# Fused decoder layer on eight cores: one bias load per head, LayerNorm rows spread by TensorE, one more gather slot, dots in place, and the first two K units with their x in two 8 KB-row loads

**Profile.** How to read it: one execution, slowest core, us unless ns; L and a number is a source line. 1 busy time by engine, 2 the same in 40 slices (tenths; PEclk the granted TensorE clock), 3 DMA queues, 4 the chain that set the end, 5 groups by cost and what they waited for, 6 DMA issues and landing times.

```text
span 719.8 us, 5870 instructions; the slowest of 8 cores (711.3 to 719.8 us)
## 1 busy us (share of the span) xinstructions
PE 511.7 (71%) x2142; PEld 256.2 (36%) x2142; DVE 368.8 (51%) x670; ACT 139.2 (19%) x247; POOL 145.9 (20%) x150
## 2 busy tenths in 40 slices
PE   7889989999999999718655454656555555554554
PEld 6667646678477845203111010111111111111112
DVE  3675879997411012545565846734444444443444
ACT  4565453425322210301010100100000000000001
POOL 1001000020000000235233432433332233333300
PEclk9999999999999999959956665565656566555567
DMA  8999998769999999999999999999999999999992
GB/s 226 318 331 294 320 325 283 206 164 275 325 340 336 335 321 338 333 336 339 329 331 337 336 334 333 331 337 338 337 336 332 333 334 341 331 341 326 336 342 81
DMA packets 33789, 225.36 MB, mean 313 GB/s; under 512 B 3928, under 2 KB 4952, under 8 KB 7392
## 3 DMA queue, kind: packets, MB, share of 16 engines
q0 software_dynamic: 18432, 134.23, 55.0%
q1 hardware_dynamic: 12912, 84.15, 35.9%
q10 hardware_dynamic: 2416, 6.61, 3.9%
HBM read 224.43 MB, written 0.54 MB: 313 GB/s over the span
## 4 chain that ended last, share of the span: by engine, by line
DMA 51%; PE 33%; DVE 6%; issue 5%; POOL 2%; ACT 1%; SPq 0%; DVEq 0%; ACTq 0%
DMA raw<-peer_u,idx 42%; PE psum L822 6%; PE psum L884 6%; PE psum L835 6%; DMA raw<-weights 5%; PE psum L923 4%; DMA raw<-peer_v,idx 3%; PE psum L848 3%; POOL raw L496 2%; PE psum L907 2%; PE psum L858 2%; DVE junk L1419 1%; PE psum L964 1%; PE psum L974 1%; DVE raw_low L1136 1%
## 5 line engine op out<-in xcount | busy, mean ns | idle before, releaser
L1096 PE MATMUL psum<-raw,spread 128*64 128x512 f32 x512 | 202.1, 933 | 165.7 <-DMA raw<-peer_v,idx 153.4
L1419 DVE SCALAR_TENSOR_TENSOR junk<-raw,x 128x2048 f32<-128x2048 f32 x64 | 146.6, 2291 | 183.7 <-DMA raw<-peer_u,idx 183.7
L1096 PEld LDWEIGHTS psum<-raw,spread 128*64 128x64 f32 x512 | 48.6, 187 | 317.6 <-DVE spread L1428 183.2
L496 POOL DMA_INDIRECT raw<-peer_u,idx x64 | 60.1, 939 | 351.3 <-DVE junk L1419 222.4
L1136 DVE TENSOR_TENSOR raw_low<-raw,hi 128x1024 fp32r<-128x1024 f32 x55 | 65.2, 1222 | 48.9 <-ACT hi L548 48.9
L797 ACT ACTIVATE gelu<-dots 128x1 f32<-128x1 f32 x64 | 12.5, 202 | 347.9 <-DVE junk L1419 347.8
L496 POOL DMA_INDIRECT raw<-peer_v,idx x64 | 70.5, 1102 | 19.5 <-issue 18.6
L548 ACT ACTIVATE hi<-raw 128x1024 fp32r<-128x1024 f32 x55 | 55.6, 1054 | 47.8 <-DMA raw<-weights 42.1
L822 PE MATMUL psum<-actT,hi 128*128 128x512 f32 x128 | 41.2, 404 | 6.9 <-DVE raw_low L1129 3.6
L480 POOL TENSOR_TENSOR bias_t<-bias_t,pars 128x512 f32<-128x512 f32 x8 | 11.2, 1398 | 169.3 <-DMA bias_t<-bias_rows 169.3
L848 PE MATMUL psum<-hi,actT 128*94 128x512 f32 x128 | 40.0, 394 | 2.6 <-DVE raw_low L1136 2.5
(11 more groups left out here) (184 smaller groups left out, 498.8 us busy)
## 6 DMA issues: line engine op xcount, KB each, us to landing
raw<-weights SPq DMA_DIRECT2D x71, 1024.0 KB, 16.7
raw<-x_loads SPq DMA_DIRECT2D x4, 1024.0 KB, 17.0
x_rest<-x_restT SPq DMA_DIRECT2D x3, 832.0 KB, 17.9
bias_t<-bias_rows ACTq DMA_DIRECT2D x16, 128.0 KB, 7.4
gb<-gb_second ACTq DMA_DIRECT2D x1, 1024.0 KB, 12.0
gb<-gb_first ACTq DMA_DIRECT2D x1, 1024.0 KB, 13.0
keysT<-keys_t ACTq DMA_DIRECT2D x1, 1024.0 KB, 10.9
raw<-peer_u,idx POOLq DMA_INDIRECT x64, 22.4
```

The source lines that it names most:

```text
L496: nc.gpsimd.indirect_dma_start(row_buffer(slots[s]), None, table[0], bass.IndirectOffsetOnAxis(idx[:, j:j + 1], 0)).then_inc(arrived[s], 16)
L1096: last = nc.tensor.matmul(psum[h * OWN:(h + 1) * OWN, ACC[b], :], spread[:, j % SPREADS, :], row_buffer(v_slots[j % len(v_slots)])[:, (2 * ...
L1419: nc.vector.scalar_tensor_tensor(junk[:, :], row_buffer(u_slots[s]), 1.0, x1[:, :], ALU.mult, ALU.mult, accum_out=dots[:, j:j + 1]).then_i ...
```

**Old kernel.**

- time, median of 3 runs: 719.58 us (719.18 to 721.24)
- the profiled execution's own time: 721.68 us
- its span on the core shown (6), first to last instruction: 719.8 us
- spans of the eight cores: 711.3 to 719.8 us
- HBM read / written by the core: 224.43 MB / 0.54 MB, 313 GB/s over the span
- DMA by queue: gathers, SP's loads, ScalarE's loads: 134.23 MB, 84.15 MB, 6.61 MB
- busy: PE, DVE, ACT, POOL: 71%, 51%, 19%, 20% of the span

**Task.**

```python
proj = x @ w_in                      # q1q2 | k1k2 | v | glu columns
A = differential_attention(q, k, v)  # 8 heads, bias by distance, causal
B = swish(LN(causal_conv31(glu)))    # 1024 channels
x = LN(alpha * x + concat(A, B) @ w_out, ln1_g, ln1_b)
# PEER: 8 heads x top 16 of 16384 experts for each token
act = gelu(x . peer_u[e]);  ffn = sum(g * act * peer_v[e])
x = LN(alpha * x + ffn, ln2_g, ln2_b)
```

**Modification.**

- Loads of x and of load 0: two loads `first_rows` of 1 MB with 8 KB rows. The first holds x of channel tiles 0 and 1 (all 512 columns) and the weights of unit 0, the second the weights of unit 1 and x of tiles 2 and 3. They land in `stages`, which lie across the slots 0, 1 and 2; `x_tail` 0 and 1 and `x_rest` 0 and 1 go away, the last three `x_tail` loads become one. GpSimd copies the own columns of tiles 0 to 3 into `x_tail`. Loads 4 and 5 wait for the slots 0 and 2 until the staged x is used.
- Bias: one load of each head (partitions 0 to 63); GpSimd adds the mask twice, once across into partitions 64 to 127 and once in place.
- LayerNorm rows: `gb1`, `gb2` and their loads go away. One 32 KB load brings 16 rows of 512; TensorE spreads them over the tokens into PSUM, those of the first norm in place of the `keep_clock` matmuls, those of the second after the scores; the first norm reads PSUM, the second SBUF after ScalarE has copied at the 25th dot.
- Slots: `gb1` and `junk` leave one more (19, 15 of them for `v`). The dots write their products over the `u` row and no longer wait for the dot before.

```diff
-PART_AT = {("K", 0): 0, ("K", 1): 1, ("G", 2): 2, ("G", 4): 3, ("G", 6): 4, ("K", 2): 2, ("K", 4): 3, ("K", 6): 4}
+TAIL_AT = ("G", 0)
+REST_AT = {("K", 2): 1, ("K", 4): 2, ("K", 6): 3}
+FIRST_SLOT, STAGE_SLOTS = 1, (0, 2)
...
-FREE_AT = ([-1] * RAW_SLOTS + [at("K", 12 + n // 2) for n in range(KEY_SLOTS)]
-           + [at("O", 0)] + [at("O", 3)] * 3 + [at("O", 7)] + [at("K", 14)] * LATE_KEY_SLOTS + [at("X", 7)])
+FREE_AT = ([-1, -3, -1] + [-2] * (RAW_SLOTS - 3) + [at("K", 12 + n // 2) for n in range(KEY_SLOTS)]
+           + [at("O", 0)] + [at("O", 3)] * 3 + [at("O", 7)] + [at("K", 14)] * LATE_KEY_SLOTS + [at("X", 7)] * 2)
...
+                elif s in STAGE_SLOTS:
+                    sp.wait_ge(stage_lo, 2 + UK * STAGE_SLOTS.index(s))
+                    sp.wait_ge(stage_own, STAGE_SLOTS.index(s) + 1)
...
+            for n in range(2):
+                sp.dma_start(stages[n][:, :], first_rows[n]).then_inc(stage_in[n], 16)
...
-                pool.wait_ge(bias_in[h % 2], 32 * (h // 2 + 1))
-                b = bias_t[:, h % 2, :]
-                nc.gpsimd.tensor_tensor(b, b, pad_s, ALU.add).then_inc(bias_ok, 1)
+                pool.wait_ge(bias_in[h % 2], 16 * (h // 2 + 1))
+                b = bias_t[0:OWN, h % 2, :]
+                nc.gpsimd.tensor_tensor(bias_t[OWN:P, h % 2, :], b, pad_s[0:OWN, :], ALU.add).then_inc(bias_ok, 1)
+                pool.wait_ge(bias_ok, 2 * h + 1)
+                nc.gpsimd.tensor_tensor(b, b, pad_s[0:OWN, :], ALU.add).then_inc(bias_ok, 1)
...
+            def stage_own_rows(n):
+                pool.wait_ge(stage_in[n], 16)
+                for kt in range(n * UK, (n + 1) * UK):
+                    last = nc.gpsimd.tensor_copy(x_tail[:, kt, TAIL - OWN:TAIL], stage_x(kt)[:, T - OWN:T])
+                last.then_inc(stage_own, 1)
...
                 if u == 0:
-                    act.wait_ge(first_in[0], 16)
-                    nc.scalar.activation(hi[:, 0, 0, :], unit_raw(0)[:, 0, :], ACT.Copy).then_inc(first_hi, 1)
-                    act.wait_ge(first_in[1], 16)
-                    nc.scalar.activation(hi[:, 0, 1, :], unit_raw(0)[:, 1, :], ACT.Copy).then_inc(unit_hi, 1)
+                    act.wait_ge(stage_in[0], 16)
+                    stage_high([0])
+                    nc.scalar.activation(hi[:, 0, 0, :], stage_w(0)[:, 0, :], ACT.Copy).then_inc(first_hi, 1)
+                    stage_high([1])
+                    nc.scalar.activation(hi[:, 0, 1, :], stage_w(0)[:, 1, :], ACT.Copy).then_inc(unit_hi, 1)
...
-                for m in range(2):
-                    act.dma_start(bias_t[m * OWN:(m + 1) * OWN, h % 2, :],
-                                  bass.AP(bias_rows, h * BV, [[1, OWN], [1, T]])).then_inc(bias_in[h % 2], 16)
+                act.dma_start(bias_t[0:OWN, h % 2, :], bass.AP(bias_rows, h * BV, [[1, OWN], [1, T]])).then_inc(bias_in[h % 2], 16)
...
-                act.dma_start(gb2[:, :, :], gb_second).then_inc(gb2_in, 16)
...
-                act.dma_start(gb1[:, :, :], gb_first).then_inc(gb1_in, 16)
+                act.dma_start(gb_rows_s[:, :], gb_rows).then_inc(gb_in, 16)
...
+                        nc.scalar.activation(gb2[:, part, b * CB:(b + 1) * CB], psum[:, GB2_BANKS[part][b], :], ACT.Copy).then_inc(gb2_ok, 1)
...
+                for h in range(2):
+                    last = nc.tensor.matmul(psum[h * OWN:(h + 1) * OWN, bank, :], row_pick[:, row + h, :], gb_rows_s[:, :], start=True, stop=True)
...
-            then("A", 15, keep_clock, 7, X1_BANKS[3])
+            then("A", 15, first_norm_rows, 0)
             then("A", 15, join_first)
-            then("A", 15, keep_clock, 10, X1_BANKS[3])
+            then("A", 15, first_norm_rows, 1)
...
-                dve.wait_ge(gb1_in, 16)
+                    dve.wait_ge(gb1_ok, 3 + b)
...
-                if j:
-                    dve.wait_ge(dot_ok, j)
-                nc.vector.scalar_tensor_tensor(junk[:, :], row_buffer(u_slots[s]), 1.0, x1[:, :], ALU.mult, ALU.mult,
-                                               accum_out=dots[:, j:j + 1]).then_inc(dot_ok, 1)
+                row = row_buffer(u_slots[s])
+                nc.vector.scalar_tensor_tensor(row, row, 1.0, x1[:, :], ALU.mult, ALU.mult, accum_out=dots[:, j:j + 1]).then_inc(dot_ok, 1)
```

More of the change, by code:

```diff
@@ L170, in window_parts @@
 def window_parts(u, tail, rest):
[L172 to L177, removed]
+    if unit(u) == TAIL_AT:
+        tail(0)
+    if unit(u) in REST_AT:
+        rest(REST_AT[unit(u)])
 class Steps:
@@ L274, in layer @@
              + [MISC, KT_AT, KT_AT + SLOT_BYTES, QBLK, EX]
-             + [ACTT + (KEY_SLOTS + n) * SLOT_BYTES for n in range(LATE_KEY_SLOTS)] + [PT + SLOT_BYTES])
+             + [ACTT + (KEY_SLOTS + n) * SLOT_BYTES for n in range(LATE_KEY_SLOTS)] + [PT, PT + SLOT_BYTES])
     assert MISC + SLOT_BYTES <= PR_END and EX + SLOT_BYTES <= BIAS_END and QBLK + SLOT_BYTES <= CONV_END
@@ L324, in layer, with stage_x, stage_w @@
     u_slots, v_slots = ring[0:1] + ring[2:5], ring[1:2] + ring[5:]
+    assert slot_of[0] == FIRST_SLOT and tuple(slot_of[4:6]) == STAGE_SLOTS
+    stages = [place(f"stage{n}", [P, D], F32, RAW + FIRST_SLOT * SLOT_BYTES + (2 * n - 1) * UK * CB * 4)[0] for n in range(2)]
+    def stage_x(kt):
+        n = kt // UK
+        col = ((n + n + kt % UK) * CB) if n else kt * CB
+        return stages[n][:, col:col + CB]
+    def stage_w(n):
+        return stages[n][:, (1 - n) * UK * CB:(2 - n) * UK * CB].rearrange("p (j c) -> p j c", j=UK)
     def row_buffer(s):
@@ L334, in sem @@
             return ctx.enter_context(nc.semaphore(name))
-        tail_in, rest_in = ([sem(f"{n}_in{i}") for i in range(len(PARTS))] for n in ("tail", "rest"))
+        tail_in, rest_in = sem("tail_in"), [sem(f"rest_in{i}") for i in range(len(PARTS))]
+        stage_in = [sem("stage_in")]
+        stage_hi, stage_lo, stage_own = sem("stage_hi"), sem("stage_lo"), sem("stage_own")
         tail_hi, tail_lo, rest_hi, rest_lo = sem("tail_hi"), sem("tail_lo"), sem("rest_hi"), sem("rest_lo")
-        first_in, first_hi, first_lo = [sem(f"first_in{n}") for n in range(UK)], sem("first_hi"), sem("first_lo")
+        first_hi, first_lo = sem("first_hi"), sem("first_lo")
         raw_in = [sem(f"raw_in{s}") for s in range(ROOMS)]
+        stage_in.append(raw_in[FIRST_SLOT])
         unit_hi = sem("unit_hi")
@@ L534, in _, with stage_high @@
         def _(act):
+            def stage_high(kts):
+                for kt in kts:
+                    nc.scalar.activation(actT[:, kt, 0, :], stage_x(kt), ACT.Copy).then_inc(stage_hi, 1)
             def high(u):
@@ L772, in _ @@
                 if n == 11:
-                    then("X", 7, load_last_norm)
-            then("X", 7, load_first_norm)
+                    then("X", 7, load_norm_rows)
             then("V", 15, head_squares)
@@ L862, in query_unit @@
                 if b == 0 and r == 0:
-                    for i in range(len(PARTS)):
-                        pe.wait_ge(tail_in[i], 16)
+                    pe.wait_ge(tail_in, 16)
+                    pe.wait_ge(stage_own, 2)
                 if r == 0:
@@ L987, in keep_clock, with norm_rows, first_norm_rows, last_norm_rows @@
                     nc.tensor.matmul(psum[:, bank, 0:P], ones[:, :], ones[:, :], start=True, stop=True)
+            def norm_rows(row, bank):
+                for h in range(2):
+                    last = nc.tensor.matmul(psum[h * OWN:(h + 1) * OWN, bank, :], row_pick[:, row + h, :], gb_rows_s[:, :], start=True, stop=True)
+                return last
+            def first_norm_rows(part):
+                pe.wait_ge(gb_in, 16)
+                pe.wait_ge(pick_ok, 1)
+                for b in range(2):
+                    norm_rows(4 * part + 2 * b, GB1_BANKS[part][b]).then_inc(gb1_ok, 1)
+            def last_norm_rows():
+                for part in range(2):
+                    for b in range(2):
+                        norm_rows(8 + 4 * part + 2 * b, GB2_BANKS[part][b]).then_inc(gb2_ps, 1)
             def join_first():
@@ L1610 @@
     shared = {n: np.ascontiguousarray(np.asarray(a)) for n, a in shared.items()}
+    k_first = shared["weights"][0]
     in_maps = []
@@ L1623 @@
                               np.broadcast_to(pad_row, (P, T))], axis=1)
-        own = {"x_tailT": turned[:, :, REST:], "x_restT": turned[:, :, :REST], "x_loads": np.stack([in_slot_order(window[:, n * CB:(n + 1) * CB]) for n in range(D // CB)]),
+        first = [np.concatenate([turned[:, kt, :] for kt in range(2)] + [k_first[:, 0:UK * CB]], axis=1),
+                 np.concatenate([k_first[:, UK * CB:]] + [turned[:, kt, :] for kt in range(2, STAGED)], axis=1)]
+        own = {"first_rows": np.stack(first), "x_tailT": turned[:, :, REST:], "x_restT": turned[:, :, :REST], "x_loads": np.stack([in_slot_order(window[:, n * CB:(n + 1) * CB]) for n in range(D // CB)]),
                "x_own": x[c * OWN:(c + 1) * OWN].reshape(OWN, 2, HALF).transpose(1, 0, 2).reshape(P, HALF), "par": par}
```

112 lines of the change are left out of this document (70 added, 42 removed).

**Estimate beforehand.** The end was taken as set by when the first expert names are known and the weight bytes still queued then; -3.0 - 1.0 + 0.5 - 3.8 = -7.3 us, from 719.58 to 712.3 us, range 707 to 717.5.

**Effect.** Run time went down by 0.73%.

The changed kernel took 715.95 us, median of 6 runs, against 720.41 for the kernel before in 6 runs beside it: a ratio of 0.9927, with an interval of 0.9912 to 0.9943. By the ratio that is 5.2 us less, by the two medians 4.5, where 7.3 were forecast. The profiled execution took 716.33 us; the mean span of its eight cores is 711.8 us, against 716.9 before. In some executions some cores stand at a lower granted clock (0.81 for long stretches on the chips of the first eight experiments): for that, one run of 753.89 us is left out of the ratio and such cores out of the means of those experiments, which name the cores they are over.

The account below looks back on a forecast made before the run.

Parts of the forecast that it names:

- the two places that set the end: When the first expert names are known, and how many bytes of weights are still queued then.
- The spreading itself: TensorE's matmuls spreading the LayerNorm rows in place of matmuls of ones: 0 us, bounds -0.3 to +1.7.
- The bound: Upper end for the spreading, +1.7 us: clock falls behind shorter matmuls, half speed over the first four of W.
- Bias once: Eight of sixteen 128 KB bias loads go; first two heads' loads save DMA before 105 us: -1.0 us (0 to -1.4).
- From 200 us on DMA is full: Reading of the stretches: DMA stays full from 200 us with 18 slots, so another slot only lengthens the queue.
- The masks: Second GpSimd mask per head delays VectorE 1.0 us each, six masks 0 to 6.0 us: +0.5 taken (0 to +4.0).
- the forecast's signs: What would show it right, among them convolution products on VectorE stretched twice per head.
- The start: First 20 us of DMA: two 1 MB loads with 8 KB rows replace small pieces, -3.0 us (+4.3 to -4.5).
- Full clock and a first matmul before 9 us: Sign of a right forecast at TensorE's start, with DMA at about 285 GB/s in the first 20 us.
- LayerNorm rows: 2.06 MB less DMA moves queued weights out from among the gathers: -3.8 us (0 to -5.2).
- Slot and dots: A 19th slot lengthens the queue, 0 (0 to -1 us); dots keep 2.29 us, hidden behind the gathers, 0.
- the gathers start into an idle DMA: Rival: the 2.06 MB end as idle between 290 and 310 us; -3.5 us, 716.1; chance 0.12.

Follow-up runs that it names:

- the first eight experiments: Eight edited or repeated versions of the changed kernel, each timed beside the kernel before; ratios from 0.9942 to 1.0006.
- nine: The kernel before, without an edit, on the chip of the last four runs: ratio 0.9992 to before, mean span 716.0 us.
- ten: The changed kernel, without an edit, on the same chip as nine: 715.57 us, ratio 0.9921 to the kernel before.
- experiments 5 and 6: 5: the changed kernel without an edit, ratio 1.0006 to before. 6: the kernel of experiment 1 (spreading over 128 partitions) again, 0.9965.
- experiments 8 and 11: 8: the kernel of experiment 1 with the bias loaded twice and one mask per head, ratio 0.9959 to before; 11 is eleven.
- eleven: Changed kernel with spreading over 128 partitions, bias loaded twice and one mask per head: 713.05 us, ratio 0.9885 to the kernel before.
- twelve: The kernel of eleven with 18 slots: ratio 0.9897 to the kernel before, mean span 708.3 us.
- experiment 2: Changed kernel with matmuls of ones put back around the spreading and its first group moved behind the attention transposes: ratio 0.9993 to before.
- experiment 7: The kernel of experiment 1 with the old start (x in small pieces, load 0 in two quarters and a half): ratio 0.9974 to before.
- nine to twelve: The kernel before, the changed kernel, eleven, and eleven with 18 slots, on one chip: ratios 0.9992, 0.9921, 0.9885, 0.9897 to before.
- experiments 1 to 4: Experiment 1, experiment 2, experiment 3, and a fourth: changed kernel with 18 slots, old LayerNorm tiles and clock matmuls back, ratio 0.9957 to before.
- experiment 3: The changed kernel with the slot of gb1 taken out again, so 18 slots: ratio 0.9981 to the kernel before.
- experiment 1: The changed kernel with norm rows and picks padded by 112 zero rows, spreading over 128 partitions: ratio 0.9942 to the kernel before.

**Why the prediction was right, and where not.**

The sign and the two places that set the end were right, and the range reached far enough; of the terms, two failed, both to the side of too much gain. Between nine and ten, on one chip, the first norm comes 2.4 us earlier (start, bias and masks, forecast 3.5), the clock takes 2.0 back before the names (forecast 0), and behind the first gather 4.0 come back (forecast 3.8): 4.4 of the 4.5 measured. That the time lies in the range is owed to the range's width as well as to the terms.

- **The spreading itself, 0 us: failed.** It cost 2.0 us from norm to names and 2.7 at the end (experiments 5 and 6). The bound named a fall of the clock and a price, 1.7, which the first eight records of W fill alone (3.68 against 1.94). The reason was another: the bound spoke of shorter matmuls, but over 128 partitions they are as short (1.89 us) and the clock stays; it is the 16 partitions. What failed is the value taken: for "0" only the durations of the matmuls themselves stood, which are nearly right (1.93 for the 1.75 worked out), and what comes behind them was left to the bound.
- **Bias once, -1.0: failed.** The loads of the first two heads did lie in a full stretch, but TensorE's marks do not move with them (experiments 8 and 11). A byte saved ahead of a stretch in which slots, not bytes, are the limit is handed on to that stretch and lost there: at 240 to 250 us. "From 200 us on DMA is full" was read as if it would stay so with fewer bytes.
- **The masks, +0.5: right in size, its price for one mask too high.** From the fourth stretch of K to the first norm it takes 162.4 us with one mask per head (nine, eleven, twelve and the first trace) and 162.4 to 163.0 with two, mean 162.75 of eight profiles (without experiment 2); on the chip of nine and ten the difference is 0.1. The maps' factors before (core 6) and after (core 4) and the masks after, in the view of the tiles (min, median, max ns), then a mask of the timeline with the VectorE instructions beside it, and the next mask:

```profile
L1271 DVE TENSOR_SCALAR jmat<-pair_sum,rsum,sign x8: 314/316/1099, 135.6 to 188.3; 128x64 f32<-128x64 f32 x8
...
L1354 DVE TENSOR_SCALAR jmat<-pair_sum,rsum,sign x8: 314/665/1098, 132.1 to 185.6; 128x64 f32<-128x64 f32 x8
```

```profile
L500 POOL TENSOR_TENSOR bias_t<-bias_t,pars x8: 1284/1490/2668, 59.4 to 174.8; 64x512 f32<-64x512 f32 x8
L502 POOL TENSOR_TENSOR bias_t<-bias_t,pars x8: 1268/1314/2159, 62.2 to 176.2; 64x512 f32<-64x512 f32 x8
```

```profile
130.97 2.17 POOL L500 TENSOR_TENSOR bias_t<-bias_t,pars 64x512 f32<-64x512 f32 x1 [62.17 <-DMA bias_t<-bias_rows]
131.26 0.42 DVE L1289 TENSOR_TENSOR conv_pr<-conv_in,pars 128x256 f32<-128x256 f32 x1
131.60 0.42 DVE L1300 TENSOR_TENSOR conv_y<-conv_pr,conv_y 128x256 f32<-128x256 f32 x1
...
132.13 1.07 DVE L1354 TENSOR_SCALAR jmat<-pair_sum,rsum,sign 128x64 f32<-128x64 f32 x1
...
133.23 1.27 POOL L502 TENSOR_TENSOR bias_t<-bias_t,pars 64x512 f32<-64x512 f32 x1
```

  Half the partitions indeed take the same 1.28. But the convolution instructions that start inside the mask of 130.97 take their usual 0.42, and that mask 2.17: here GpSimd waits for VectorE; the map's factor behind them, at 132.13, then takes 1.07 instead of 0.31. Counted on every core from 125 to 190 us, what VectorE's instructions take above the shortest of their form (where that is over 0.15 us) is 3.3 us in the first trace before and 2.8 in nine, 4.5 and 4.2 in the first trace after and in ten: 1.2 to 1.4 us for six masks more, not 6.0. Most of it lies in map factors; convolution products are not stretched twice per head, as the forecast's signs had it. The Trainium skill says in "SBUF — State Buffer", section "Who interferes with whom", that issue order decides who blocks; these rows agree.
- **The start, -3.0: right in kind, at the upper end in size.** Full clock and a first matmul before 9 us came on the core shown (9.1 to 9.3 in the means); DMA reached 267 to 268 GB/s in the mean instead of 285, as the first MB landed at 6.58 on the core shown and at 7.1 to 7.3 in the means, not at 5.1. It is worth 1.6 to 2.0 in experiment 7. Between nine and ten, with the bias in it, the second and fourth stretch of K begin 2.3 and 2.5 earlier; between nine and eleven, which has the new start and the bias of before, 2.6 and 2.9.
- **LayerNorm rows, -3.8: right in size in the first two traces and on the chip of nine to twelve.** (Its own working, 5.1 less 1.4, gives 3.7.) More than half of the weights among the gathers went (2.89 MB to 1.09), the lower rate there costs 2.0 us instead of the 1.4 of idle time, and behind the first gather 4.5 us came back in the first two traces and 4.0 between nine and ten. On the chip of experiments 1 to 4 the same bytes, with a slot, brought 2.2.
- **Slot and dots, 0:** nothing that can be told from 0; the dots are unchanged.

With the clock held and the bias loaded as before, eleven gives as much as was forecast for the change: 716.0 to 708.4 in the means, 7.6 us, 2.9 of them at the first gather and 4.7 behind it. That the sum agrees is luck in part: eleven has neither the bias's -1.0 nor the masks' +0.5 in it, and behind the first gather more came back than forecast. The rival "the gathers start into an idle DMA" named 716.1, close to the median measured, but by another way: most of the bytes did come back, and what is missing went with the clock (2.0) and ahead of the first norm (1.1).

**What to carry to other kernels.**

Where a change replaces work that only held the clock, the price of the work behind it at half clock is a term of the sum and not a bound; look at the stretch behind it in the first profile. Before a saved byte is given a price, ask for the next stretch in which the queue waits for slots: here what the bias saved ahead of it ended there as idle DMA, and what came back were bytes that had still been queued when the gathers began. Marks along one engine (first matmul, first norm, first gather) tell parts of 0.3 to 2 us apart where the time of a run cannot.

**What the runs showed of the hardware that was not expected.**

TensorE's granted clock fell to 0.50 (1.2 GHz) behind matmuls on 16 partitions on all eight cores of the first trace, on core 4 after the engine had been busy 4.00 of the 4 us before; it fell in the other two profiles of the changed kernel and in experiment 3 too. With 128 partitions, 112 of them zeros, the same matmuls took as long, and on cores 2 to 7 of experiment 1 and all eight of eleven the clock stayed at 1.00. And a GpSimd mask beside a busy VectorE took up to 2.67 us, where one with VectorE idle beside it took 1.29 (core 4 of the first trace after, at 174.85 us).
